# A two-layer decoder step: token values and decays read back from DRAM, and the chunk stage restaged

## The diff under test

Token values and the chunk's rows of decays are written to DRAM once and read back: each sample's row of 1,552 values goes to all 128 partitions by a DMA, and so do the cumulative decays of each group of four heads (256 KB a group). The matmuls that spread them are gone. In the chunk stage the tiles are read where they lie (no copies), the masked exponent is formed by ScalarE as exp(-relu(.)), the causal mask becomes a product with 0 and 1 on the scores, and the transposes and scaled values of chunk c + 1 are formed between the output groups of chunk c, with two buffers for them. The sample's output matmuls go behind the projection of a later tile, and the transposes of token values behind one tile. Three of the constants that divide the turned tiles over the stages differ: 20 turns instead of 26 in the output projection, 40 instead of 34 in the query stage.

```diff
 EXPERTS = KEYS * KEYS
-TURN_IN, TURN_SAMPLE, TURN_CHUNK, TURN_OUT, TURN_QUERY = 52, 8, 8, 26, 34
+TURN_IN, TURN_SAMPLE, TURN_CHUNK, TURN_OUT, TURN_QUERY = 52, 8, 8, 20, 40
+TURNS_BY_TILE = (2, 2, 2, 2, 9, 1, 1, 1)
...
-            for s in (small_out, states_out, ck_seg, ck_S, ck_ye, ck_st, ck_m, s_new, s_ye, s_bc, act_x, rot_x, *st_s):
+            for s in (small_out, states_out, s_new, s_ye, act_x, rot_x, *st_s):
...
+                    if g == 0:
+                        sp.wait_ge(cum_out, 16 * (l + 1))
+                        for c in range(NCH):
+                            for q in range(4):
+                                if c > 0:
+                                    sp.wait_ge(ck_dec, 4 * (l * NCH + c - 1) + q + 1)
+                                    sp.wait_ge(ck_ec, 4 * (l * NCH + c - 1) + q + 1)
+                                sp.dma_start(cum_bc[:, q, :, :].rearrange("p r j -> p (r j)"),
+                                             cum_rows[l][4 * c + q:4 * c + q + 1, :].to_broadcast([128, 4 * CH])).then_inc(ld_cum[q], 16)
...
+
+                passed_on(0)
+                passed_on(1)
                 for n in range(NS):
-                    store_one(n, sample_out)
-                    if n + 2 < TURN_SAMPLE:
-                        load_one(n + 2, sample_in)
-                    if n + RING < NS:
-                        load_state(n + RING)
+                    if n + 2 < NS:
+                        pool.wait_ge(s_new, l * NS + n + 1 + 1)
+                        spread(n + 2)
+                        passed_on(n + 2)
+                    if 1 <= n and n + RING - 1 < NS:
+                        load_state(n + RING - 1)
+                pool.wait_ge(r_one, 64 * (l * ONES + TURN_SAMPLE - TURN_TWO))
+                apart(pool)
+                pool.dma_start(blk[:, :, :], wblk[l]).then_inc(ld_blk, 16)
+                pool.wait_ge(s_new, l * NS + NS + 1)
+                pool.dma_start(head_rows[0:H_SSD, :, :], row_vals[l]).then_inc(ck_r, 16)
                 pool.wait_ge(ck_0, l + 1)
                 apart(pool)
                 for i in range(TURN_SAMPLE, TURN_SAMPLE + 2):
                     load_one(i, chunk_in)
...
-                    pool.wait_ge(ck_seg, 4 * (l * NCH + c) + 1)
-                    rows = hT[0:H_SSD, 0:4, 0:SEQ].rearrange("p i (c j) -> p i c j", j=CH)
-                    pool.tensor_copy(crow[0:H_SSD, :, :], rows[:, :, c, :]).then_inc(ck_r, 1)
...
-                            mm(PS[:, 4 + g, :], one, rm_s[0:NS, g * 512:(g + 1) * 512], start=True, stop=True)
-                        mm(PS[:, 6, :], one, rm_s[0:NS, D + H_SSD:RW], start=True, stop=True)
-                        pe.wait_ge(s_ye, n + 1)
-                        mm(PS[:, 7, 0:H_SSD], one, rm_s[0:NS, D:D + H_SSD], start=True, stop=True).then_inc(s_bc, 1)
...
+                def sample_outputs(n):
+
+                    b, o = n % RING, 4 + n % RING
+                    pe.wait_ge(s_new, l * NS + n + 1 + 1)
+                    if n >= RING:
+                        pe.wait_ge(s_ye, l * NS + n - RING + 1 + 1)
...
+                    last.then_inc(s_y, 1)
+
+                project(8, 0)
+                token_values()
+                for s in range(1, RING):
+                    project(8, s)
+                for n in range(NS):
+                    project(9 + n // RING, n % RING)
+                    sample_outputs(n)
...
+                def turned_inputs(c):
+
                     it = l * NCH + c
-                    pe.wait_ge(ck_x, 2 * it + 2)
-                    pe.wait_ge(ck_r, it + 1)
-                    pe.wait_ge(ck_ye, 2 * it + 1)
+                    if c > 0:
+                        pe.wait_ge(ck_v, 2 * it)
+                        pe.wait_ge(ck_mr, 2 * it)
                     for i in range(8):
-                        pe.transpose(PS[:, i // 4, (i % 4) * CH:(i % 4 + 1) * CH], xc[:, i, :], ident)
+                        pe.transpose(PS[:, i // 4, (i % 4) * CH:(i % 4 + 1) * CH], now(XBC + i, c), ident)
+                    for h in range(H_RET):
+                        last = mm(PS[:, 6, h * CH:(h + 1) * CH], now(KV + h, c), now(Q + h, c), start=True, stop=True)
+                    last.then_inc(ck_x, 1)
...
+                def turned_keys(c):
+
+                    it = l * NCH + c
+                    if c > 0:
+                        pe.wait_ge(ck_S, 6 * it)
+                    for i in range(2):
+                        pe.transpose(PS[:, 2, i * CH:(i + 1) * CH], now(XBC + 8 + i, c), ident)
+                    for g in range(2):
+                        mm(PS[:, 2, (2 + g) * CH:(3 + g) * CH], now(XBC + 8 + g, c), now(XBC + 10 + g, c), start=True, stop=True)
...
+                        pe.transpose(PS[:, 4, i * CH:(i + 1) * CH], now(KV + 4 + i, c), ident)
...
+                        last = pe.transpose(PS[:, 3, i * CH:(i + 1) * CH], now(KV + i, c), ident)
                     last.then_inc(ck_t, 1)
...
-                        seg, cum = 7 - q % 2, 2 + q % 2
-                        mm(PS[:, seg, :], mask[:, 0, :], mask[:, 1:2, :].to_broadcast([128, 4, CH]),
-                           start=True, stop=False, skip_group_check=True)
-                        for r in range(4):
-                            h = 4 * q + r
-                            pick = C[0:H_SSD, K_ID + h:K_ID + h + 1].to_broadcast([H_SSD, CH])
-                            o = slice(r * CH, (r + 1) * CH)
-                            mm(PS[:, seg, o], pick, crow[0:H_SSD, 0, :], start=False, stop=(r == 3), skip_group_check=True)
-                            last = mm(PS[:, cum, o], pick, crow[0:H_SSD, 0, :], start=True, stop=True)
-                        last.then_inc(ck_seg, 1)
...
-                    decays(0)
-                    decays(1)
+
+                def retention_outputs(c):
+
...
+                def outputs(c, q):
+
+                    it = l * NCH + c
+                    pe.wait_ge(ck_m, 12 * it + 3 * q + 3)
+                    if q == 0:
+                        pe.wait_ge(ck_v, 2 * it + 1)
+                    if c > 0 and q % 2 == 0:
...
+                def chunk_states(c):
+
+                    it = l * NCH + c
+                    pe.wait_ge(ck_v, 2 * it + 2)
+                    pe.wait_ge(ck_k, it + 1)
+                    mm(PS[:, 3, :], btok[:, 0, :], vend[c % 2][:, 0:8, :], start=True, stop=True)
                     pe.wait_ge(ck_sc, it + 1)
-                    mm(PS[:, 5, :], btok[:, 0, :], vend[:, 0:8, :], start=True, stop=True)
-                    outputs(3)
-                    pe.wait_ge(ck_exp, 20 * it + 20)
-                    mm(PS[:, 2, :], btok[:, 1, :], vend[:, 8:16, :], start=True, stop=True)
+                    mm(PS[:, 2, :], btok[:, 1, :], vend[c % 2][:, 8:16, :], start=True, stop=True)
+                    pe.wait_ge(ck_ye, 3 * it + 1)
                     for h in range(H_RET):
-                        last = mm(PS[:, 3, h * CH:(h + 1) * CH], kend[:, h, :], vtok[:, h, :], start=True, stop=True)
+                        last = mm(PS[:, 4, h * CH:(h + 1) * CH], kend[:, h, :], vtok[:, h, :], start=True, stop=True)
                     last.then_inc(ck_st, 1)
...
+                turned_inputs(0)
+                pe.wait_ge(ck_r, 16 * (l + 1))
+                for c in range(NCH):
+                    for i, r in enumerate((R_CUM, R_DT, R_TE)):
+                        last = pe.transpose(PS[:, 7, (3 * c + i) * H_SSD:(3 * c + i + 1) * H_SSD], head_rows[0:H_SSD, r, c * CH:(c + 1) * CH],
+                                            C[0:H_SSD, K_ID:K_ID + H_SSD])
+                last.then_inc(ck_rows, 1)
+                turned_keys(0)
+                pe.wait_ge(ck_tok, l + 1)
+                pe.wait_ge(ck_0, l + 1)
+                for c in range(NCH):
+                    retention_outputs(c)
+                    outputs(c, 0)
+                    outputs(c, 1)
+                    if c + 1 < NCH:
+                        turned_inputs(c + 1)
+                    outputs(c, 2)
+                    chunk_states(c)
+                    outputs(c, 3)
+                    if c + 1 < NCH:
+                        turned_keys(c + 1)
...
+                def from_start(c, q):
+
+                    n = 4 * (l * NCH + c) + q
+                    act.wait_ge(ld_cum[q], 16 * (l * NCH + c) + 16)
+                    if 4 * c + q > 1:
+                        act.wait_ge(ck_y, n - 1)
+                    A(ec[:, q % 2, :, :].rearrange("p a b -> p (a b)"), cum_bc[:, q, :, :].rearrange("p a b -> p (a b)"), ACT.Exp).then_inc(ck_ec, 1)
+
+                def between(c, q):
+
+                    for r in range(4):
+                        h = 4 * q + r
+                        own.mark(A(dec[:, q % 2, r, :], cum_bc[:, q, r, :], ACT.Relu, scale=-1.0, bias=toks[:, c, 0, h:h + 1]))
+                    own.settle()
+                    A(dec[:, q % 2, :, :], dec[:, q % 2, :, :], ACT.Exp, scale=-1.0).then_inc(ck_dec, 1)
...
```

(174 more changed lines are left out.)

223 lines of the change are left out of this document (94 added, 129 removed).

## What the kernel has to compute

```python
def layer(x, pos, state, w):
    h = rmsnorm(x, n1)
    z, xbc, dt, q, k, vr, g, gate, xr = jnp.split(h @ w_in, ...)      # 44 tiles of 128 features
    y_ssd, ... = ssd_group(...); y_ret, ... = retention_group(...); y_lru, ... = rglru_group(...)
    x = x + concatenate([y_ssd, y_ret, y_lru]) @ w_out
    x = x + peer_ffn(rmsnorm(x, n2))          # 128 chosen experts of 16384 for each token

def chunked_scan(q, k, v, log_a, s0):         # S_t = exp(log_a_t) S_(t-1) + k_t^T v_t,  y_t = q_t S_t
    cum = cumsum(log_a)                       # within a chunk
    decay = exp(where(causal, cum[i] - cum[j], -inf))
    y_intra = ((q @ k^T) * decay) @ v
    chunk_states = k^T @ (v * exp(cum[last] - cum))
    s = s * exp(cum[last]) + chunk_states     # carried from chunk to chunk
    y = y_intra + (q @ s_in) * exp(cum)
```

## Baseline

| what | before |
|---|---|
| median time of three runs | 4259.23 us |
| time of the profiled execution, its span | 4268.97 us, 4267.2 us |
| mean granted TensorE clock | 0.956 |
| TensorE, VectorE, ScalarE, GpSimd busy | 94%, 63%, 15%, 39% of the span |
| layer 0, last input tile copied / last chunk's output copied / last half unit's sum squared | 449.9 / 573.5 / 736.8 us |
| one sample's output matmuls (lines 708 and 711) | 1.84 and 1.03 us |
| one sample's broadcast matmuls (lines 700 to 703), sixth sample / seventh | 2.9 / 5.6 us |
| ScalarE's two tile copies ahead of a chunk, table load before them | 1.48 and 1.47, 1.28 us |

### Its profile

How to read it: one execution, slowest core, us unless ns; L and a number is a source line. 1 busy time by engine, 2 the same in 40 slices (tenths; PEclk the granted TensorE clock), 3 DMA queues, 4 the chain that set the end, 5 groups by cost and what they waited for, 6 DMA issues and landing times. The chain is left out here.

```text
span 4267.2 us, 46948 instructions
## 1 busy us (share of the span) xinstructions
PE 4014.8 (94%) x17030; PEld 3023.0 (71%) x17030; DVE 2695.2 (63%) x5494; ACT 648.0 (15%) x1103; POOL 1670.5 (39%) x1926
## 2 busy tenths in 40 slices
PE   8999888999999998999999997889999999989997
PEld 6877767865556666888878776778655566668886
DVE  4843373379999983454557424643899999834444
ACT  1200340021112320000012004301111123200000
POOL 2421114423333454666434211144233334546662
PEclk9987899999999999999999888999999999999999
DMA  6964219968888998999779632299688889989996
GB/s 241 338 230 158 76 51 329 332 223 324 303 307 297 371 389 328 366 374 378 304 252 334 209 131 74 85 318 342 239 317 298 310 309 370 392 327 373 372 380 229
DMA packets 399144, 1213.72 MB, mean 284 GB/s; under 512 B 43024, under 2 KB 125040, under 8 KB 398320
## 3 DMA queue, kind: packets, MB, share of 16 engines
q0 software_dynamic: 202880, 689.81, 44.9%
q1 hardware_dynamic: 142128, 474.39, 30.2%
q10 hardware_dynamic: 53952, 47.19, 3.3%
HBM read 974.27 MB, written 236.97 MB: 284 GB/s over the span
## 5 line engine op out<-in xcount | busy, mean ns | idle before, releaser
L866 PE MATMUL PS<-hT,AR 128*128 128x392 f32 x4096 | 1373.0, 496 | 7.8 <-issue 4.1
L866 PEld LDWEIGHTS PS<-hT,AR 128*128 128x128 f32 x4096 | 778.0, 192 | 564.8 <-issue 14.7
L907 PE MATMUL PS<-AR 128*128 128x264 f32 x4096 | 922.5, 389 | 32.8 <-DMA AR<-v_tab 32.8
L644 PE MATMUL PS<-hT,ring 128*128 128x260 f32 x3840 | 894.8, 397 | 17.9 <-DVE hT L1170 10.5
L907 PEld LDWEIGHTS PS<-AR 128*128 128x128 f32 x4096 | 783.2, 191 | 172.0 <-issue 27.6
L644 PEld LDWEIGHTS PS<-hT,ring 128*128 128x128 f32 x3840 | 759.4, 199 | 146.0 <-issue 12.1
L1193 DVE STREAM_TRANSPOSE AR<-AR 128x1024 f32<-128x1024 f32 x240 | 293.7, 1237 | 469.8 <-DMA AR<-u_tab 322.2
L564 POOL DMA_INDIRECT AR<-v_tab,AR x312 | 349.1, 1119 | 567.0 <-DVE AR L1538 504.9
L1538 DVE SCALAR_TENSOR_TENSOR AR<-AR 128x1024 f32<-128x1024 f32 x308 | 395.2, 1283 | 25.7 <-DMA AR<-v_tab,AR 8.8
L1569 DVE TENSOR_TENSOR AR<-AR 128x264 f32<-128x264 f32 x256 | 93.9, 428 | 502.2 <-DMA AR<-hidden 502.2
L463 POOL DMA_DIRECT2D AR<-u_tab x248 | 141.4, 572 | 645.7 <-DVE AR L1193 538.5
(11 more groups left out here) (268 smaller groups left out, 3483.9 us busy)
## 6 DMA issues: line engine op xcount, KB each, us to landing
AR<-u_tab SPq DMA_DIRECT2D x64, 2048.0 KB, 12.8
AR<-v_tab SPq DMA_DIRECT2D x64, 2048.0 KB, 11.9
AR<-u_tab POOLq DMA_DIRECT2D x248, 512.0 KB, 6.4
u_rows<-AR POOLq DMA_DIRECT2D x448, 256.0 KB, 6.2
ring<-w SPq DMA_DIRECT2D x152, 512.0 KB, 6.4
hidden<-AR SPq DMA_DIRECT2D x64, 784.0 KB, 15.4
gates<-AR ACTq DMA_DIRECT2D x12, 2816.0 KB, 34.0
AR<-gates SPq DMA_DIRECT2D x64, 528.0 KB, 12.9
```

Of the source, the lines that this page charges most:

```text
L644: last = mm(PS[:, 2 * b + h, 0:HALF], ring[:, s, k, :], src[:, k0 + k, hs(h)], start=(first and k == 0), stop=(final and k == 7), skip_gro ...
L866: last = mm(PS[:, i % 4, 0:SIDE], U[j % 2][:, e, k, :], hT[:, k, T - SIDE:T], start=(k == 0), stop=(k == KT - 1))
L907: last = mm(PS[:, d, 0:DENSE], V[b][:, e, d * 128:(d + 1) * 128], W[b][:, e, :], start=(i == 0 and e == 0), stop=(i == NTG - 1 and e == TG ...
```

## Forecast, written ahead of the run

TensorE's order of work was taken to bound both rebuilt stages (sample and chunk). Per layer 48 + 34 - 5 + 1 = 78 us, 156 in all, gave 4103 us; allowing for unseen DMA waits 4112, range 4060 to 4185.

## Measured

Change in run time: -3.1%.

The changed kernel takes 4135.14 us (median of four runs, 4124.82 to 4137.7) against 4259.46 us, a ratio of 0.9693 with a 95% interval of 0.967 to 0.9716: 124 us less. The profiled execution took 4137.7 us, its span is 4135.9 us, and the mean granted clock is 0.963.

What follows compares the result with a forecast made beforehand.

Steps and rivals of the forecast that it cites:

- the sum: Predicted gain per layer: 48 + 34 - 5 + 1 = 78 us, 156 us in all.
- Sample stage: Layer part at about 280 to 450 us: without broadcasts it takes 122 us instead of 170, 48 us less.
- full clock would come back: In the sample stage: a projection tile costs 7.1 us at full clock, instead of 9.55 us at the low clock.
- Chunk stage: The 123 us stage of four chunks: VectorE bounds a chunk at 22 us; four chunks and the ends give 34 us less.
- its wait for the keys' transposes: VectorE in each chunk: 3 us for the keys' transposes after the state update, within the 22 us.
- The later entry: Start of the chunk stage, behind the last state stores and reloaded rows: gives back 5 us a layer.
- 1 us for the stages behind the chunks: Output projection: six turns move behind it, but transfers bound both sides, so only 1 us a layer is gained.
- The strongest way to the other side: Spread rows, tile turns and state traffic queue: sample 22 us, chunk 32, ending at 4290 us; slower had chance 0.05.
- the 18 us a sample: Old sample-stage cost as read: projection tile 9.55 us, outputs about 2.9, eight-row broadcast matmuls 5.6 at the low clock.
- The 5.6 us of broadcasts: Sample stage before the change: one sample's eight-row broadcast matmuls cost 5.6 us at the low clock.

## Afterwards

### Why the prediction was right, and where it was not

The time of 4135 us lies in the predicted range of 4060 to 4185 us, 23 us from the 4112 that was named. That it came so near is partly luck: three terms of the sum were wrong, and their errors cancelled.

- **Cause of the outcome.** The largest part is the sample stage: it gained 64.5 us in layer 0, by taking out the matmuls that spread each sample's values from eight rows, and by transposing the token values behind one tile, so that TensorE no longer stands still ahead of the samples. Per sample the stage went from 16.7 to 10.4 us. With such eight-row matmuls put back into the changed kernel a sample took 15.9 us and the kernel 84 us more (4219); with the same ones on 128 rows, 14.3 us and 61 us more (4196). So, by differences, of the 6.3 us a sample 2.6 are the matmuls' own time at full clock (2.64 us where the clock was 1.00), about 1.3 (14.3 - 10.4 - 2.6) is clock lost with any such matmuls, 1.6 (15.9 - 14.3) clock lost to their few rows, and 0.8 is waits, order and slightly wider matmuls. The seven intervals between eight samples make 44 us. The other 21 are at the two ends of the stage: two standstills of TensorE (3.25 and 3.67 us), the first sample's broadcasts (5.6 us), and smaller pieces.
- **Sample stage, predicted 48 us a layer, measured 64.5.** I had it take 122 us, with waits for the added transfers. They did not come: it took 106 us with TensorE always busy, at 314 GB/s. That full clock would come back was assumed, and nearly did (0.95).
- **The clock.** Before, the clock was 0.80 while TensorE was busy for 159.86 of 160 us. The Trainium skill, "TensorE: Matmul & The Clock Gate", section "Part 1: The HAM clock gate", puts the gate down to how busy the engine has recently been. The trace agrees only in part: with eight-row matmuls among its work the clock was 0.78 with TensorE busy for 100 of 100 us, so here what the busy time was spent on counted too. Right behind the first group of the matmuls that were put back, the clock was 0.50 with eight rows and 1.00 with 128.
- **Chunk stage, predicted 34 less 5, so 29 us a layer; measured 17.9 in layer 0 and 23.1 in layer 1.** The pace was right: that VectorE would bound a chunk at 22 us, where 21.2, 24.3 and 23.4 were measured, and so was its wait for the keys' transposes (3 predicted, 3.34 seen). The term was too large because I gave four chunks the saving of a period, where only three periods shortened, by 23.6 us in all (the third from 29.4). The later entry, put at 5 us, cost 3.5: from the last input tile's copy to the first chunk's output copy it is 33.2 us instead of 29.7, as VectorE and ScalarE wait for the last sample's state store, which lands 11.1 us after its issue. At the end of the stage 2.2 us more go (5.0 instead of 2.8 us to the first sigmoid), where ScalarE waits 3.09 us for the last turned tile's store.
- **The step that failed: 1 us for the stages behind the chunks.** Six turned table tiles had moved from the output projection into the query stage, and I counted 1 us because transfers would bound both sides. But the output projection, up to the queries, gained 12 us, since TensorE no longer stands still there (61 of 61 us busy). And what I left out was the other end of the same transfers: the last turn. It now ends 22 us after the last scores instead of 4 us ahead of them, and VectorE's choice of experts waits for it. That gave back 28.6 us in layer 0 and 29.4 in layer 1. So where I counted 1 us gained, some 17 were lost. With an eighth of the bytes loaded for the last 32 table tiles the kernel took 4071.85 us and gave nothing back.
- **The new division of the turned tiles was a loss.** With 26 of them in the output projection and 34 in the query stage as before, in place of 20 and 40, the otherwise changed kernel took 4100.3 us, 35 less. With fewer turns ahead of the norm the DMA engines are busy to only 0.40 around it (0.74 with the old division), and the stretch behind runs at 0.96 to 0.97 either way, so the lost transfers are never made up.
- **The strongest way to the other side** (transfers queue up until a sample takes 22 us and a chunk 32, for a time of 4290 us) did not come: 10.4 and 21 to 24 us. Its time was also too low for its own paces: against the 18 us a sample that I read before (9.55, 2.9 and 5.6), 22 us for each of eight samples add 64 us in two layers, which gives more than 4320. The 5.6 us of broadcasts was no typical sample either; they took 2.9 to 5.7 us.

### What to carry to other kernels

When an early stage gets faster, look for the stream that runs beside it at its own pace and ask when its last piece is due: here table tiles turned at DMA speed took back 28.6 of 94.4 us in layer 0. Where such a stream is bound by transfers, a rebalance that lets TensorE run through can lose time if it leaves the DMA engines idle anywhere; judge it by the end of the stream. And a small matmul should be priced with the clock of the work behind it.

### What the runs showed of the hardware

- With TensorE busy all of the time, its granted clock over the samples was 0.79 with eight-row matmuls between full tiles (311 to 423 us), 0.86 with the same ones on 128 rows (317 to 417 us) and 0.93 without (312.3 to 386 us). Why 128 rows still cost clock is open; the dips lie right behind the one-column output matmuls.
- Rows that a DMA spreads over 128 partitions ran beside state loads, stores and table tiles at 314 GB/s over 106 us without holding up TensorE.
- Under such traffic a store of 256 KB landed 11.1 us after its issue (388.38 us), where the median over the whole kernel before was 3.0 us.
